# A transformer block with 32 streamed experts: the gather in three parts, and four smaller reorderings

### What is the reference?

```python
def reference(x, ...):
    h = rms_norm(x, g_attn_norm[l])
    x = x + token_mixer(h, positions, w_in[l], ...)
    h = rms_norm(x, g_ffn_norm[l])
    x = x + moe_ffn(h, w_router[l], b_router[l], w_gu[l], b_gu[l], w_down[l], b_down[l])
    return rms_norm(x, g_final)

def expert_ffn(xb, w_gu, b_gu, w_d, b_d):      # w_gu 1024 x 2048, w_d 1024 x 1024, for each expert
    gu = xb @ w_gu + b_gu
    gate = jnp.minimum(gu[..., :EXPERT_FF], SWIGLU_LIMIT)
    up = jnp.clip(gu[..., EXPERT_FF:], -SWIGLU_LIMIT, SWIGLU_LIMIT)
    glu = gate * jax.nn.sigmoid(SWIGLU_ALPHA * gate)
    return ((up + 1.0) * glu) @ w_d + b_d
```

### What was edited?

Five things. The gather is cut into three parts: features 0 and 1 into `turn_bank`, 2 and 3 into `up_bank` (both taken by ScalarE), and 4 to 7 into `turn_bank` again, which PE now does behind the first chunk of the even expert and VectorE takes. The 13th load goes out as two quarters and a half, each quarter when PE has used it. In the first norm, g is turned by a transpose of its own between the two halves of x; the other vectors and the root matmuls move behind the first four matmuls of the small projection. The last expert's third load comes in halves. Two pairs of filler matmuls stand ahead of two waits of PE in the router's stage.

```diff
-LAST_GU = (0, 2, 3, 4)
+LAST_GU = ((0, 2, 4), (0, 2, 3, 4))
...
-        sp.wait_ge(half_chunk_used, 1)
-        load_half(AHEAD, 0, half_chunk_here)
+        for q in range(2):
+            sp.wait_ge(half_chunk_used, q + 1)
+            part = slice(SLOT // 4 * q, SLOT // 4 * (q + 1))
+            sp.dma_start(expert_slot(AHEAD)[:, part], weights(AHEAD // PER_E, 0)[:, part]).then_inc(half_chunk_here, 16)
...
-            act.wait_ge(gather_done, pair * 2 + 1)
-            for k in range(4):
-                nc.scalar.activation(xg[:, k, :], up_bank[:, k * P:k * P + P], ACT.Copy, scale=gain[:, k:k + 1])\
-                  .then_inc(xg_front if k == 3 else act_step, 1)
+            for i, b in ((0, turn_bank), (1, up_bank)):
+                act.wait_ge(gathered[i], pair + 1)
+                for k in (2 * i, 2 * i + 1):
+                    nc.scalar.activation(xg[:, k, :], b[:, k * P:k * P + P], ACT.Copy, scale=gain[:, k:k + 1])\
+                      .then_inc(xg_here[i] if k % 2 else act_step, 1)
...
-        for t in range(TT):
-            mean_square(t, t)
-        for t in range(TT):
-            rsqrt(t, t)
-            nc.vector.tensor_scalar(diag[:, t, :], ident[:, :], tiny[:, 6 + t:7 + t], None, ALU.mult)\
-              .then_inc(diag_ready, 1)
-        bank_full(dve, "vecT")
-        nc.vector.tensor_copy(vecT[:, :], bank[7][:, 0:35]).then_inc(read[7], 1)
-        was_read(dve, "vecT")
+        mean_square(0, 0)
+        bank_full(dve, "gT")
+        nc.vector.tensor_copy(vecT[:, 0:KT], bank[7][:, 0:KT]).then_inc(read[7], 1)
+        mean_square(1, 1)
+        was_read(dve, "gT")
...
             pe.wait_ge(x_here[t], 16)
+            if t:
+                pe.wait_ge(g_here, 16)
+                filled("gT", nc.tensor.transpose(bank[7][:, 0:KT], vec[0:KT, :], ident[0:KT, 0:KT]))
...
-        pe.wait_ge(vec_here, 16 * 5)
-        filled("vecT", nc.tensor.transpose(bank[7][:, 0:35], vec[0:35, :], ident[0:35, 0:35]))
-        pe.wait_ge(consts, 3)
-        pe.wait_ge(diag_ready, TT)
-        for t in range(TT):
-            ins = mm(bank[6][:, t * P:t * P + P], ones[:, :], diag[:, t, :])
-        filled("rT", ins)
+        def turn_roots():
+            pe.wait_ge(vec_here, 16 * 4)
...
                 if half:
                     filled(f"small{t}", ins)
+                elif t == 0:
+                    turn_roots()
...
             take_bank(pe, f"hT{i}")
+            if i == 3:
+                stay_busy(bank[3], 2)
             was_read(pe, f"o{i}")
...
                 if k % 4 == 0:
+                    if k and t:
+                        stay_busy(bank[2], 2)
                     was_read(pe, f"hT{2 * t + k // 4}")
...
-        def gather(pair, i):
-
+        def gather(pair, part):
             pe.wait_ge(s_ready, pair * 2 + 1)
-            b = (up_bank, turn_bank)[i]
-            for k in range(4):
+            b = (turn_bank, up_bank, turn_bank)[part]
+            for f in ((0, 1), (2, 3), (4, 5, 6, 7))[part]:
                 for t in range(TT):
-                    ins = mm(b[:, k * P:k * P + P], hn[:, t, in_tile(4 * i + k)], su[:, t, :],
-                             t == 0, t == TT - 1)
-            ins.then_inc(gather_done, 1)
+                    ins = mm(b[:, f % 4 * P:f % 4 * P + P], hn[:, t, in_tile(f)], su[:, t, :], t == 0, t == TT - 1)
+            ins.then_inc(gathered[part], 1)
...
+                                if f == 0 and j and i % 2 == 0:
+                                    pe.wait_ge(xg_here[1], it * (m // 2) + (i // 2 + 1 + redone))
...
-                            if u == 0 and last and f == 0:
-                                ins.then_inc(half_chunk_used, 1)
+                                if u == 0 and last and f == 0:
+                                    ins.then_inc(half_chunk_used, 1)
...
+                        if ch == 0 and i % 2 == 0:
+                            gather(it * (m // 2) + (i // 2 + redone), 2)
...
                     if i % 2:
+                        gather(it * (m // 2) + (i // 2 + 1 + redone), 1)
+                        pe.wait_ge(gate_read, n + 2)
                         gather(it * (m // 2) + (i // 2 + 1 + redone), 0)
-                        pe.wait_ge(gate_read, n + 2)
-                        gather(it * (m // 2) + (i // 2 + 1 + redone), 1)
```

More of the change, by code:

```diff
@@ L65 @@
 MAGIC = 12582912.0
-USES = ([(f"xT{i}", i) for i in range(4)] + [("vecT", 7), ("rT", 6)] + [("small0", 4), ("small1", 5)]
+USES = ([(f"xT{i}", i) for i in range(4)] + [("gT", 7), ("vecT", 7), ("rT", 6)] + [("small0", 4), ("small1", 5)]
         + [(f"qk{i}", 6 + i % 2) for i in range(8)] + [("v0", 0), ("v1", 1)]
@@ L201, in build @@
     vec = home(TURN_SLOT, TT * N_SMALL + TT * QK, [P])
+    rest_vec = home(TURN_SLOT, TT * N_SMALL + TT * QK + P, [P])
     mask = part(0, [2, 3 * P], small)
@@ L278, in build @@
     x_here = [sem(f"x_here{t}") for t in range(TT)]
+    g_here = sem("g_here")
     vec_here = sem("vec_here")
@@ L288, in build @@
     gfin_here = sem("gfin_here")
-    last_gu_here = [sem(f"last_gu_here{k}") for k in range(3)]
+    last_gu_here = [[sem(f"last_gu_here{h}{k}") for k in range(2 + h)] for h in range(2)]
     last_down_here = [[sem(f"last_down_here{h}{k}") for k in range(2 + h)] for h in range(2)]
@@ L367, in build @@
     p_ready = sem("p_ready")
-    gather_done = sem("gather_done")
-    xg_front = sem("xg_front")
+    gathered = [sem(f"gathered{i}") for i in range(3)]
+    xg_here = [sem(f"xg_here{i}") for i in range(2)]
     xg_back = sem("xg_back")
@@ L601, in _ @@
                 load_pair(n, it)
-        for n in range(2 * AHEAD + turns * BODY, NE * PER_E - 3):
+        for n in range(2 * AHEAD + turns * BODY, NE * PER_E - 4):
             sp.wait_ge(chunk_done, last_in_slot(n) + 1)
             load_expert(n)
-        for n in range(NE * PER_E - 3, NE * PER_E):
+        for n in range(NE * PER_E - 4, NE * PER_E):
             sp.wait_ge(chunk_done, last_in_slot(n) + 1)
             src = weights(NE - 1, n % PER_E)
-            ends, here = (((LAST_GU, last_gu_here),) + tuple(zip(LAST_ROWS, last_down_here)))[n - (NE * PER_E - 3)]
+            ends, here = tuple(zip(LAST_GU + LAST_ROWS, last_gu_here + last_down_here))[n - (NE * PER_E - 4)]
             for k, (lo, hi) in enumerate(zip(ends, ends[1:])):
@@ L700, in _ @@
     def _(act):
[L701 to L705, removed]
+        act.dma_start(vec[0:8, :], g_attn[0].rearrange("(k p) -> k p", p=P)).then_inc(g_here, 16)
+        act.dma_start(rest_vec[0:2, :], g_q_a[0].rearrange("(k p) -> k p", p=P)).then_inc(vec_here, 16)
+        act.dma_start(rest_vec[2:3, :], g_kv_a[0:1, :]).then_inc(vec_here, 16)
+        act.dma_start(rest_vec[3:19, :], b_merge[0].rearrange("b (k p) -> (b k) p", p=P)).then_inc(vec_here, 16)
+        act.dma_start(rest_vec[19:27, :], g_ffn[0].rearrange("(k p) -> k p", p=P)).then_inc(vec_here, 16)
         act.wait_ge(consts, 3)
@@ L725, in evac @@
               .then_inc(read[BANK[name]], 1)
-        was_read(act, "vecT")
+        was_read(act, "gT")
         for i in (2, 3):
@@ L807, in _ @@
         split_hi(7, (0,))
+        was_read(act, "vecT")
         def heads_hi(pair):
@@ L1015, in _ @@
             n[0] += 1
+        for t in range(TT):
+            rsqrt(t, t)
+            nc.vector.tensor_scalar(diag[:, t, :], ident[:, :], tiny[:, 6 + t:7 + t], None, ALU.mult)\
+              .then_inc(diag_ready, 1)
+        bank_full(dve, "vecT")
+        nc.vector.tensor_copy(vecT[:, KT:35], bank[7][:, 0:35 - KT]).then_inc(read[7], 1)
+        was_read(dve, "vecT")
         bank_full(dve, "rT")
@@ L1314, in take_gather @@
         def take_gather(pair):
-            dve.wait_ge(gather_done, pair * 2 + 2)
+            dve.wait_ge(gathered[2], pair + 1)
             nc.vector.tensor_tensor(xg[:, 4:8, :], turn_bank.rearrange("p (k s) -> p k s", k=4),
@@ L1336, in _ @@
         dve.sem_inc(up_read, 1)
-        take_gather(0)
         bank_full(dve, "wT")
@@ L1357, in experts @@
             redone = rounds > 1
+            take_gather(0)
             if redone:
@@ L1503, in _ @@
                     filled(f"xT{i}", ins)
-        pe.wait_ge(vec_here, 16 * 5)
-        filled("vecT", nc.tensor.transpose(bank[7][:, 0:35], vec[0:35, :], ident[0:35, 0:35]))
-        pe.wait_ge(consts, 3)
-        pe.wait_ge(diag_ready, TT)
-        for t in range(TT):
-            ins = mm(bank[6][:, t * P:t * P + P], ones[:, :], diag[:, t, :])
-        filled("rT", ins)
+        def turn_roots():
+            pe.wait_ge(vec_here, 16 * 4)
+            take_bank(pe, "vecT")
+            filled("vecT", nc.tensor.transpose(bank[7][:, 0:35 - KT], rest_vec[0:35 - KT, :],
+                                               ident[0:35 - KT, 0:35 - KT]))
+            pe.wait_ge(consts, 3)
+            pe.wait_ge(diag_ready, TT)
+            for t in range(TT):
+                ins = mm(bank[6][:, t * P:t * P + P], ones[:, :], diag[:, t, :])
+            filled("rT", ins)
         for half in range(2):
@@ L1833, in experts @@
```

(16 more changed lines are left out.)

### What does the profiler show before the change?

How to read it: one execution, slowest core, us unless ns; L and a number is a source line. 1 busy time by engine, 2 the same in 40 slices (tenths; PEclk the granted TensorE clock), 3 DMA queues, 4 the chain that set the end, 5 groups by cost and what they waited for, 6 DMA issues and landing times.

```text
span 1095.6 us, 13355 instructions
## 1 busy us (share of the span) xinstructions
PE 1031.8 (94%) x5340; PEld 509.5 (47%) x5340; DVE 274.8 (25%) x544; ACT 264.6 (24%) x511; POOL 46.9 (4%) x95
## 2 busy tenths in 40 slices
PE   8999999999999999999999999998999998899997
PEld 6979997543434343434343434343433334343433
DVE  5677775211111111111111111111101111111113
ACT  5766665211111111111111111111101111111113
POOL 3062210000000000000000000000000000000000
PEclk9999999999999999999999999999999999999999
DMA  9942699899999999999999999999999999999995
GB/s 328 343 172 78 231 332 374 341 398 434 432 429 434 428 433 429 435 431 432 432 431 432 431 433 433 428 434 432 432 432 431 431 433 433 428 426 427 428 424 242
DMA packets 30568, 431.90 MB, mean 394 GB/s; under 512 B 2955, under 2 KB 4038, under 8 KB 14790
## 3 DMA queue, kind: packets, MB, share of 16 engines
q1 hardware_dynamic: 30224, 431.01, 93.4%
q0 software_dynamic: 240, 0.42, 0.2%
q10 hardware_dynamic: 70, 0.02, 0.0%
HBM read 430.39 MB, written 1.05 MB: 394 GB/s over the span
## 4 chain that ended last, share of the span: by engine, by line
PE 71%; DMA 23%; DVE 4%; ACT 1%; issue 1%; another core or an unknown queue 0%; SPq 0%; DVEq 0%; ACTq 0%
PE psum L1474 67%; DMA ring<-in_w_gu 22%; PE psum L1900 2%; DVE small L1394 1%; DVE small L1384 1%; DVE small L1395 1%; DVE small L1389 1%; ACT small L924 1%; DMA x<-in_x 0%; PE psum L1642 0%; DVE small L1391 0%; PE psum L1884 0%; SPq L541 0%; PE psum L1719 0%
## 5 line engine op out<-in xcount | busy, mean ns | idle before, releaser
L1474 PE MATMUL psum<-ring,x 128*64 128x512 f32 x2048 | 456.0, 599 | 14.8 <-DMA ring<-in_w_gu 14.7
L1474 PEld LDWEIGHTS psum<-ring,x 128*64 128x64 f32 x2048 | 148.3, 138 | 303.7 <-issue 291.0
L1474 PE MATMUL psum<-ring,small 128*64 128x512 f32 (+1 forms) x1056 | 228.3, 586 | 26.0 <-DVE small L1395 25.7
L1384 DVE TENSOR_TENSOR small<-psum,small 128x512 f32<-128x512 f32 x31 | 21.4, 692 | 520.7 <-PE psum L1900 520.7
L1474 PEld LDWEIGHTS psum<-ring,small 128*64 128x64 f32 (+1 forms) x1056 | 71.5, 136 | 169.6 <-issue 127.0
L924 ACT ACTIVATE small<-psum 128x512 f32<-128x512 f32 x62 | 33.6, 594 | 368.0 <-PE psum L1474 368.0
L935 ACT ACTIVATE x<-psum 64x512 f32<-64x512 f32 x62 | 36.6, 591 | 262.6 <-PE psum L1474 261.9
L1474 PE MATMUL psum<-h_hi,w 128*128 128x256 f32 x384 | 78.6, 294 | 0.0
L1474 PE MATMUL psum<-x,small 128*128 128x512 f32 x136 | 65.3, 605 | 0.9 <-DVE x L1426 0.9
L1474 PE MATMUL psum<-small,hn 128*128 128x128 f32 x512 | 64.0, 284 | 0.0
L1474 PEld LDWEIGHTS psum<-small,hn 128*128 128x128 f32 x512 | 62.9, 200 | 0.0
(11 more groups left out here) (249 smaller groups left out, 649.5 us busy)
## 6 DMA issues: line engine op xcount, KB each, us to landing
ring<-in_w_gu SPq DMA_DIRECT2D x48, 4096.0 KB, 40.5
ring<-in_w_down SPq DMA_DIRECT2D x24, 4096.0 KB, 38.6
ring<-in_w_gu SPq DMA_DIRECT2D x29, 2048.0 KB, 48.9
ring<-in_w_down SPq DMA_DIRECT2D x14, 2048.0 KB, 14.3
ring<-in_w_in SPq DMA_DIRECT2D x6, 2048.0 KB, 17.1
ring<-in_w_gu SPq DMA_DIRECT2D x5, 1024.0 KB, 7.7
ring<-in_w_o SPq DMA_DIRECT2D x2, 2048.0 KB, 8.3
ring<-in_w_down SPq DMA_DIRECT2D x3, 1024.0 KB, 34.4
```

Of the source, the lines that this page charges most:

```text
L1384: nc.vector.tensor_tensor(gt, turned_view[0], bias(it, u, 0), ALU.add).then_inc(gate_read, 1)
L1474: return nc.tensor.matmul(o, lhsT, rhs, start=start, stop=stop, skip_group_check=True)
```

### How long did it take before?

| | |
|---|---|
| time, median of 3 | 1094.13 us (1093.85 to 1094.44) |
| profiled execution | 1097.63 us, its span 1095.6 us |
| PE busy | 1031.8 us, 94% |
| DVE, ACT busy | 274.8 us, 264.6 us |
| DMA | 431.90 MB, mean 394 GB/s, 93.4% of 16 engines on the main queue |
| chain that ended last | PE 71%, DMA 23%, DVE 4% |
| mean granted clock | 0.991 |

### Faster or slower?

Change in run time: +1.0%.

| | before | after |
|---|---|---|
| time, median | 1094.29 us (1093.85 to 1094.46, 4 runs) | 1105.49 us (1104.9 to 1105.89, 4 runs) |
| profiled execution, span | 1097.63 us, 1095.6 us | 1105.77 us, 1103.7 us |

The ratio is 1.0103, with a 95% interval of 1.0085 to 1.012: the change made the kernel slower by 11.2 us. The four spans of the kernel after lie between 1103.1 and 1103.9 us. Those of the kernel before are less even: 19 later executions had spans of 1091.8 to 1093.8 us, while its profiled one had 1095.6. So the profiles differ by 8.1 us where the medians differ by 11.2, and I read places and durations of single waits from the traces, but the size of the effect from the medians.

A forecast was written before the change was run, and what follows sets the result against it. From the middle of the run on, PE was taken to wait for the ring's loads, so the end follows the DMA stream. Likeliest: 1094.13 - 0.94 (tail) - 0.1 (norm) = 1093.1 us, range 1090.0 to 1094.2.

The forecast's parts named there:

- the one on the gather: Last sixteen gather matmuls behind the first chunk: 13th load 2 us earlier, eaten before the 17th load; about 0.
- The step that the prediction began with: From mid-run on, PE waits for the ring, whose loads run at 428 to 433 GB/s; the end follows the DMA stream.
- The rival that I named for a slower end: Clock falls, fillers overshoot, gather's hand-offs make PE wait in each pair, ring stays late: 1096.5 us; slower 0.05.
- The clock: From 189.5 to 196 us: four fillers hold PE's clock, saving about 2.9 us, for 1090.2 us; 4 chances in 10.
- The first norm: PE's idle from 7.66 to 9.86 us shrinks, but transpose and root matmuls move into the projection: 0 to 0.2 us.
- the 13th load: Cutting the 13th load finer brings 0, since a longer gap before the 17th load eats any gain.
- the tail: Last expert's third chunk waits 0.98 us for its load before 1068.17 us; loading in halves removes it: 0.94 us.

### Why was the prediction wrong?

**The main cause.** The prediction was 1093.1 us, in a range of 1090.0 to 1094.2; it came out at 1105.49. The step that failed is the one on the gather. It said that with the last sixteen gather matmuls behind the first chunk of the first expert the 13th load starts earlier, that PE does the same work up to w_down all the same, and that a later gap of the loads eats the gain: about 0. It was worked out for the first pair of experts alone. The code does the same for each of the sixteen pairs, and in the fifteen that follow the moved matmuls had stood behind an odd expert's transposes, where PE has nothing else to do until VectorE and ScalarE have made w_down's operand. There they were free. Behind the next chunk they are not: 2.1 us a pair, and the old place becomes a wait of 1.7 us. With the gather's change alone the kernel took 1104.9 us, with everything but it 1094.08; the waits before w_down went from 15 (25.7 us) to 30 (50.7 us). Fillers of 1.95 us put into the place that was left cost 0.85 us in all, where their own time adds up to 29 us, which shows that the place is free.

PE does not step over a waiting matmul, so the order of the program decides what hides a wait. In the trace after, PE stands idle for 1.70 us before 244.42, and the next expert's w_gu matmuls start only behind w_down, at 251.31. The Trainium skill says so too, on the page "TensorE: Matmul & The Clock Gate", in "The mechanism": matmuls start and end in program order, with no reordering. The trace agrees, by those two rows.

**Why not more.** Fifteen pairs at 2.11 us (56.17 - 54.06) are 31.7 us, and the median moved by 11.2. The step that the prediction began with, that the end follows the loads, holds for the kernel before and no longer for the one after. Rows of PE in the middle and near the end show it, first before, then after:

```profile
651.85 7.09 PE L1474 MATMUL psum<-ring,small 128*64 128x512 f32 x32 [1.76 <-DVE small L1395]
...
751.67 8.79 PE L1474 MATMUL psum<-ring,x 128*64 128x512 f32 x32 [2.57 <-DMA ring<-in_w_gu]
...
1052.72 7.09 PE L1474 MATMUL psum<-ring,small 128*64 128x512 f32 x32
```

```profile
667.23 7.09 PE L1484 MATMUL psum<-ring,small 128*64 128x512 f32 x32 [1.76 <-DVE small L1405]
...
1061.83 7.09 PE L1484 MATMUL psum<-ring,small 128*64 128x512 f32 x32
```

From the first expert's w_down the first eight pairs take 432.8 us before (219.03 to 651.85) and 449.7 after (217.56 to 667.23): 16.9 us more. The next seven take 400.9 us before and 394.6 after: 6.3 us less. In the kernel before PE is faster than the ring's loads (54.1 us for a pair of experts, against 58.4 us, an estimate for the pair's 12 loads of 2048 KB at 431 GB/s), so it ran ahead until it caught up with them. Its first wait for a load ends at 693.38 us, and the seven pairs took 22 us more than at 54.1 us each. Of these, 13.7 us are waits for the ring, and some 5 us are three runs of 32 matmuls right behind such a wait at a lower granted clock (8.79 us instead of 7.09, with a granted clock of 0.73 in 750 to 755 us); the rest is open. After, PE stays at 56.2 us a pair, never catches up in sixteen pairs, and has no such wait. A slack of this kind absorbs added work up to its size, and beyond it all counts. At the last expert's w_down the two traces lie 7.9 us apart (1078.00 and 1085.91). The spans fit this: in the kernel before, whose end follows the loads, 19 of them scatter by 2.0 us, in the one after by 0.8, though these are only four.

**The rival that I named for a slower end.** I had written that the gather's new hand-offs from PE to ScalarE might make PE wait in each pair, for 1096.5 us, and gave a slower end 0.05. Its place was near (the gather, in each pair), its mechanism and size were not: in the trace after PE waits once for ScalarE's copies, 0.82 us ahead of the first expert, and in the later pairs not at all.

**The clock.** I had put 2.9 us, at 4 chances in 10, on two pairs of filler matmuls in two short waits behind the router: they might hold the granted clock. In 190 to 192 us it was 1.00 (2.4 GHz) in all three profiled executions with these fillers. Of the three without them it was 0.50 (1.2 GHz) in two, the kernel before and the one with the gather's change alone, but 1.00 in the third, which had the gather's change, fillers in the odd experts only, and the same two waits of 0.37 and 0.28 us ahead of this stretch. So the clock can hold without them, and that they hold it is not shown. Where it held and nothing else was changed, the first w_down came 3.0 us earlier than before. With the gather's change it came at the same time with the clock at 0.50 (217.57 us) and, in the full change, at 1.00 (217.56), where the first expert waited for ScalarE's copies; in the third it came at 217.04. Nor did a held clock give 2.9 us at the end: with these fillers as the only change the kernel took 1094.98 us against 1094.27, interval of the ratio 0.9997 to 1.0016. The term was laid onto the end through the load that starts the stream anew, and that link did not carry.

**The first norm, the 13th load and the tail.** I had put 0.1 us on the norm, 0 on the finer 13th load and 0.94 on the last expert's third load. Together with the fillers these parts changed the time by -0.2 us (1094.08 against 1094.27), with an interval of -1.2 to +0.9 us. So at the end the 0.94 us can be neither confirmed nor ruled out. Within the trace of these parts the wait of 0.98 us is gone, and from w_down of the last but one expert to that of the last it is 24.40 us (1050.35 to 1074.75) instead of 25.28 (1052.72 to 1078.00). But the chain still passes through a load of w_gu, which ends at 1068.31 us, ahead of the last expert's last sixteen w_gu matmuls: the end hangs on the next chunk. The norm came out close to what was stated: the first projection starts 1.09 us earlier in the trace of the full change, at 8.77 instead of 9.86 us, and with the root matmuls inside it the next projection starts at 20.75 instead of 21.00, 0.25 us.

### What carries over to other kernels?

Before you move work of an engine that runs its instructions in order, ask what it stands in front of: if the next instruction waits for another engine, the work is free where it is, up to the end of that wait, and costs its full time in a place where the engine has no wait. How much of that reaches the end depends on the slack behind it: here 11.2 of 31.7 us did. Read it from a pair of rows, the end of the filler against the end of the chain that it hides; here they lay 0.4 us apart, in one expert of two, while the other one showed the bare wait of 1.7 us. And do the sum for each turn of the loop, not for the turn that the change was made for: what happens once is worth a few us, what happens fifteen times decides.

### What did the runs show that I had not expected?

A stream of loads that is ahead in bytes need not have its next load landed earlier. In the windows of the kernel whose only change was the four fillers behind the router, the stream is about 1.1 MB ahead of the kernel before from 230 to 1070 us, 2.6 us at 431 GB/s. Yet where PE waits for a load, it goes on at nearly the same time: at 751.58 us against 751.67, and in the last expert at 1068.02 against 1068.17:

```profile
1068.02 7.09 PE L1474 MATMUL psum<-ring,x 128*64 128x512 f32 x32 [0.99 <-DMA ring<-in_w_gu]
```

The end of the stream hints at the reason. The DMA view of 1076 to 1086 us, in 40 slices of 0.25 us, first before and then with the fillers alone:

```profile
GB/s 459 426 459 360 393 426 459 442 328 410 426 393 475 311 426 393 426 426 328 328 213 213 180 115 131 49 16 66 0 0 0 0 0 0 0 0 0 0 0 0
```

```profile
GB/s 360 426 410 442 410 360 344 295 262 197 197 213 115 115 49 16 49 33 16 33 33 16 33 16 33 16 66 0 0 0 0 0 0 0 0 0 0 0 0 0
```

Before, the rate falls under 250 GB/s at 1081.0 us and is 0 from 1083.0 us. With the fillers it falls under 250 at 1078.25 us, and from 1079.5 us on it goes on for 3.25 us at 16 to 66 GB/s, until 1082.75 us. In the trace's packets of the main queue, from 1080.3 to 1082.5 us pieces of 4096 bytes follow each other one at a time, 0.16 us each. That is 26 GB/s, and one of 16 engines at 431 GB/s in all moves 27, so this looks like one engine that works alone at the end, some 3 us behind the others. The Trainium skill, on the page "DMA: Bandwidth & Descriptors", in "Why a DMA increments its semaphore by 16 and not by 1", has a DMA run on up to 16 engines that finish independently, and its data landed only with the last of them. The tail agrees with that.

PE waited for none of these last loads, so the tail itself cost nothing. But if the same engine had been behind all along, each load landed with it, and a lead of the others did not count. That is argued: no view here follows single engines. It need not be so in each execution either. In the profiled execution of the kernel with everything but the gather's change, about 1.2 MB ahead at 1070 us, the wait of 751.67 us ended at 749.40 and the span was 1092.6 us, 3.0 us shorter than that of before.
